# Paired value products: the order of TensorE's work in two attention stages of a two-block kernel

## The chip, the cores and the metric

The kernel runs on 1 core of one Trainium2 chip (trn2). The metric is device time in microseconds (us), of one launch; lower is better. The time before is the median of three runs.

## The reference, cut to what matters

The program computes two transformer blocks for one sequence of 512 tokens of width 1024 (and 256 context tokens) in float32. The change touches the softmax attention of the second block's two layers, called even and odd here. Both use heads of 64 columns, taken in pairs.

```python
def softmax_attend(q, k, v, mask=None, sink=None):
    s = jnp.einsum('bqhgd,bkhd->bhgqk', q, k).astype(jnp.float32) * (Dh ** -0.5)
    ...
        p = jax.nn.softmax(s, axis=-1)
    o = jnp.einsum('bhgqk,bkhd->bqhgd', p.astype(v.dtype), v)

# even: every block of 128 queries attends to all 512 + 256 keys; the context's queries to 256
b_l = blocked_dense_attention(q_l, jnp.concatenate([k_l, k_c], axis=1), jnp.concatenate([v_l, v_c], axis=1))
b_c = softmax_attend(q_c, k_c, v_c)
# odd: a band of 128 keys to either side (2 or 3 blocks of 128) and the 256 context keys, with a sink
```

## The kernel before, in words

The kernel is a list of stages. Within a stage each engine has its own instruction stream; behind each stage all engines meet (line 3017), so the next stage starts when the last one is done. Every matmul works on float32 operands and shows as two instructions and two weight loads in the profile.

`PairAttention` (line 623) is the stage of attention. It is built three times; the first (first block, width 512) is not changed, the even one (width 768) and the odd one (width 640) are. A unit is one block of 128 queries for two heads at once. A pack is the units of one head pair: in the even stage packs alternate between 4 units over 768 keys (6 tiles of 128) and 2 context units over 256 keys (2 tiles), 24 units in 8 packs. In the odd stage each of 8 packs has units over 512, 640, 640 and 512 keys, 32 units.

The work is software-pipelined in rounds. In round i, in this order of each engine's queue:

- TensorE makes the scores of unit i (line 748, 64 rows by 128 columns of the array in use), then transposes the probabilities of unit i-1 into PSUM in groups of up to four tiles (line 769, 128*128), then, where unit i-2 ended a pack, transposes that pack's reciprocals (line 778), then multiplies the turned probabilities of unit i-2 with the values (line 794, 128*64, the two heads in turn) into PSUM bank 7.
- VectorE adds the bias to the scores of unit i and takes the row extreme (line 878, one instruction per head, each with a short read of its accumulator), which moves the scores out of PSUM; where unit i-3 ended a pack, it scales that pack's output (line 901); it copies its share of the turned probabilities of unit i-1 from PSUM (line 367); where unit i-1 ended a pack, it makes the reciprocals (lines 919 and 929).
- ScalarE takes the exponential of unit i (line 812, per head), copies its share of the turned probabilities (line 365), and where unit i-2 ended a pack copies the pack's output out of bank 7 (line 827).

What is buffered how: scores have one buffer in both changed stages (`sbufs` is 1): three PSUM banks that hold both heads, so the scores of unit i+1 wait for both reads of unit i. Probabilities (`Pb`) and turned probabilities (`PT`) have two, by the parity of the unit; a copy into `PT` of unit j waits until the value products of unit j-2 are done. Transposes rotate through four PSUM banks (`tbanks` is 4). The output bank 7 has one buffer, a pack long.

```python
if j >= 2:
    eng.wait_ge(self.k.out_full.sem, self.av + j - 1)
```

Of the kernel before, what the change touches and what calls it, by code (L numbers as in the profile page):

```python
# [24 lines left out]
D = 1024  # L25
# [3 lines left out]
NT = ST + CT  # L29
# [17 lines left out]
OD_W = 1024 + 256  # L47
# [66 lines left out]
class Tally:  # L114

    def __init__(self, sem):
        self.sem, self.total = sem, 0
# [504 lines left out]
class PairAttention(Stage):  # L623
# [4 lines left out]

    def __init__(self, k, packs, width, off_p, off_t, sbufs, tbanks, recips, loads=None, side=None):
        super().__init__(k)
        self.packs, self.loads, self.sbufs, self.side, self.recips = packs, loads or [], sbufs, side, recips
        self.Pb = k.T[:, off_p:off_p + 4 * width].rearrange("p (b h n) -> p b h n", b=2, h=2)
        self.PT = k.T[:, off_t:off_t + 4 * width].rearrange("p (b h n) -> p b h n", b=2, h=2)
        self.units = [(pi, ui, u) for pi, pk in enumerate(packs) for ui, u in enumerate(pk["units"])]
        self.ends = {}
        for n, (pi, ui, u) in enumerate(self.units):
            self.ends[pi] = n

        owners, self.chunks, self.rb = [], [[] for _ in self.units], {}
        turn = 0
        for i in range(len(self.units) + 3):
            j = i - 1
            if 0 <= j < len(self.units):
                u = self.units[j][2]
                nb = len(u["values"])
                if nb > 4 and u["n"] == width:
                    pieces = [(g // nb, g % nb, min(4, 2 * nb - g)) for g in range(0, 2 * nb, 4)]
                else:  # L650
                    pieces = [(h, b0, bn) for h in range(2) for b0, bn in self.pieces(u)]
                for h, b0, bn in pieces:
                    self.chunks[j].append((len(owners), h, b0, bn))
                    owners.append("act" if turn % 2 else "dve")
                    turn += 1
            j = i - 2
            if 0 <= j < len(self.units) and self.ends[self.units[j][0]] == j:
                self.rb[self.units[j][0]] = len(owners)
                owners.append("dve")
        self.wide, self.width = width > 512, width  # L660
        self.t = Banks(k, owners, 3 if self.wide else 2, tbanks)
        n, m = len(self.units), len(packs)
        self.s_full = k.scores_full.reserve(2 * n)
        spills = [self.wide and u["n"] > 512 for _, _, u in self.units]
        self.spills = [sum(spills[:i + 1]) for i in range(n)]
        self.spill = k.scores_spilled.reserve(sum(spills))
        self.s_top = k.scores_topped.reserve(2 * n)
        self.p_done = k.probs_done.reserve(2 * n)
        self.av = k.out_full.reserve(n)
        self.o_out = k.out_taken.reserve(m)  # L670
        self.rd = k.recips_done.reserve(m)
        self.es = k.sinks_done.reserve(2 * m if packs[0]["sink"] is not None else 0)
        self.mul = k.packs_scaled.reserve(m)
        self.add = k.packs_added.reserve(sum(not pk["first"] for pk in packs))
        self.extra, x = {}, 0
        for pi, pk in enumerate(packs):
            if not pk["first"]:
                self.extra[pi] = x
                x += 1
        if self.loads:  # L680
            self.b_landed = [k.bias_landed[q].reserve(32 * ((len(self.loads) + 1 - q) // 2)) for q in range(2)]
            self.b_used = k.bias_used.reserve(len(self.loads))

    @staticmethod
    def pieces(u):
# [40 lines left out]
    def tensor(self, pe):  # L726
        k, N = self.k, len(self.units)
        for i in range(N + 3):
# [26 lines left out]
            j = i - 1  # L755
            if 0 <= j < N:
                u = self.units[j][2]
                for c, h, b0, bn in self.chunks[j]:
# [9 lines left out]
                            src = self.Pb[:, j % 2, of, at * P:(at + 1) * P]  # L768
                            last = pe.transpose(self.t.bank(c)[:, b * P:(b + 1) * P], src, k.ident[:, :])  # L769
                    self.t.filled(last)  # L770
            j = i - 2
            if self.ended(j) is not None:
                pi = self.units[j][0]
                pe.wait_ge(k.recips_done.sem, self.rd + pi + 1)
                r = self.rb[pi]
                self.t.may_fill(pe, r)
                for a in range(self.packs[pi]["tiles"]):
                    last = pe.transpose(self.t.bank(r)[:, a * P:(a + 1) * P], self.recips[:, a * P:(a + 1) * P], k.ident[:, :])
                self.t.filled(last)
            if 0 <= j < N:  # L780
                pi, ui, u = self.units[j]
                for c, h, b0, bn in self.chunks[j]:
                    self.t.taken(pe, c)
                if ui == 0 and pi >= 1:
                    pe.wait_ge(k.out_taken.sem, self.o_out + pi)
                if u["cmp"]:
                    for h in range(2):
                        last = pe.matmul(k.ps[64 * h:64 * h + 64, 7, 0:SEQ], u["values"][0](h),
                                         self.PT[0:NCMP, j % 2, h, 0:SEQ], start=True, stop=True)
                else:  # L790
                    nb = len(u["values"])
                    for b, v in enumerate(u["values"]):
                        for h in range(2):
                            last = pe.matmul(k.ps[64 * h:64 * h + 64, 7, ui * P:(ui + 1) * P], v(h),  # L794
                                             self.PT[:, j % 2, h, b * P:(b + 1) * P], start=(b == 0), stop=(b == nb - 1))
                last.then_inc(k.out_full.sem, 1)
# [1833 lines left out]
def two_blocks(nc, A, C, out, scratch):  # L2630
    ctx = ExitStack()
    with ctx:
        k = K()
# [60 lines left out]
        T = k.T  # L2694
# [115 lines left out]
        add = stages.append  # L2810
# [25 lines left out]
        def cols_of(ts):  # L2836
            return slice(ts[0] * P, (ts[-1] + 1) * P)
# [47 lines left out]
        packs, loads = [], []  # L2885
# [34 lines left out]
        def mod_sets(l, w, both):  # L2920
            m = (0, 3)[w]

            def col(buf, r, at):
                return lambda c: buf[:, at + c, r:r + 1]

            def gcol(r):
                return lambda c: k.mg[:, l, w, r, c:c + 1]
            sets = [(seq, gcol(0), col(k.mc[:, l], 0, m * DK))]
            return sets + ([(ctxt, gcol(1), col(k.mc[:, l], 1, m * DK))] if both else [])

        away = scratch["away"].rearrange("(t p) n -> p t n", p=P)
# [7 lines left out]
        def gated_take(gates):  # L2939
            def fn(eng, name, ch, t, c0, cn, ps):  # L2940
                g = gates[:, 0 if t < ST else 1, c0:c0 + cn]
                x = k.X[:, t, c0:c0 + cn]
                ch.wait()
                ch.step(eng.tensor_tensor(k.gtmp[:, 0:cn], ps, g, ALU.mult))
                ch.wait()
                ch.step(eng.tensor_tensor(x, x, k.gtmp[:, 0:cn], ALU.add))
                return eng.drain()
            return fn

        def gate_loads(l, m, n, to=None):  # L2950
            return [((k.gatebc if to is None else to)[:, r, :], bc(scratch["mods"], D, (l * 2 + r) * 6144 + m * D)) for r in range(n)]
# [23 lines left out]
        packs = []  # L2975
        for rr in range(4):
            for ts, lo, kt in ((seq, 0, allt), (ctxt, SEQ, ctxt)):
# [2 lines left out]
                           keys=[(lambda h, lo=lo, n=n: ekT[64 * h:64 * h + 64, 768 - n:768], n)], bias=None,  # L2980
                           values=[lambda h, t=t: ze[:, t, EVV + h * HD:EVV + (h + 1) * HD] for t in kt]) for i in ts]
                packs.append(dict(units=us, tiles=len(ts), first=True, out=k.HT[:, 4 + rr, cols_of(ts)], gate=None, sink=None))
        add(Together(k, Load(k, [(k.X[:, :, :], away)]), PairAttention(k, packs, 768, 3840, 6912, 1, 4, T[:, 10752:11264])))
        add(Together(k, Loading(k, gate_loads(0, 2, 2)),
                     Linear(k, hT, DK, A["ev_w_out_2"][0], D, allt, gated_take(k.gatebc), ["dve"] * 12,
                            norm=mod_sets(0, 1, True))))
# [10 lines left out]
        packs = []  # L2997
        for rr in range(8):
            us = []
            for i in seq:  # L3000
# [7 lines left out]
                               values=[lambda h, t=t: zo[:, t, OV + h * HD:OV + (h + 1) * HD] for t in vt]))  # L3008
            packs.append(dict(units=us, tiles=ST, first=True, out=k.HT[:, rr, 0:SEQ], gate=None,
                              sink=lambda h, rr=rr: k.sink[:, 8 * h + rr:8 * h + rr + 1], sinks=k.sink[:, rr:rr + 9:8]))  # L3010
        add(PairAttention(k, packs, 640, 4864, 7424, 1, 4, k.Z[:, NT * OD_W + D:NT * OD_W + D + 512]))
        add(Linear(k, hT, DK, A["od_w_out_2"][0], D, seq, gated_take(oddgate), ["dve"] * 8, norm=mod_sets(1, 1, False)))
        moe(1, seq, out[0])

# [114 lines left out]
```

## Time and profile before

| | |
|---|---|
| median of 3 runs | 2231.73 us (2230.83 to 2232.33) |
| the profiled execution's own time | 2235.64 us |
| its span, first to last instruction | 2233.8 us |
| mean granted TensorE clock | 0.952 of full |
| busy: TensorE (PE), its weight loads (PEld), VectorE (DVE), ScalarE (ACT), GpSimd (POOL) | 91%, 48%, 45%, 28%, 8% |
| the two changed stages | 1156 to about 1253 us, 1785 to about 1905 us |

How to read the profile's rows: times are from the span's start. A row of the page's groups gives line, engine, operation, output<-input, shapes, count, then busy time and mean ns of one, then the engine's idle time ahead of them and what ended most of it. A row of a timeline is start, length in us, engine, line, operation, output<-input and count of instructions merged, with the idle time before it and who ended it in brackets; "issue" means that the engine waited for nothing that the profile shows. A row of busy time by stretch gives the stretch, its length, then each engine's busy time with the number of instructions, the granted TensorE clock, the share of the DMA engines and GB/s. The ends of PE's matmuls are modelled, so starts of instructions are the sure thing there.

### The profile page before, as it was taken

To read this page: it belongs to the slowest core of one execution; us is meant where nothing else is said; L and a number is where in the kernel's file an instruction comes from. 1 tells how busy PE (TensorE), PEld (TensorE's weight loads), DVE (VectorE), ACT (ScalarE), POOL (GpSimd) and SP (SyncE) were. 2 spreads that over 40 slices of the span, in tenths; PEclk is the share of its full clock that TensorE was granted. 3 is DMA by queue.
4 is the path that set the end of the run, shared out by engine and by line. 5 is a ranking of instruction groups with operands and counts; after the bars stand their busy time and mean duration, and the time that the engine had idled before them with its cause. 6 is when DMAs were issued, how large, how long until landed. Compare 5 with 4: busy or idle time off the path is not lost.

```text
span 2233.8 us, 25799 instructions
## 1 busy us (share of the span) xinstructions
PE 2030.3 (91%) x9702; PEld 1064.6 (48%) x9702; DVE 996.5 (45%) x1803; ACT 620.6 (28%) x1183; POOL 183.4 (8%) x222
## 2 busy tenths in 40 slices
PE   7999999999999998999989995999929799959994
PEld 4555664444444444556467544333316388433331
DVE  2002761578775003577456335323243677252333
ACT  2003651100000002323146213334332166133441
POOL 3000110011110000122000001000020000010001
PEclk9999999999999999999999996999968899969997
DMA  9333001577663313102110007687661100067994
GB/s 282 106 76 132 30 11 48 197 264 245 235 246 137 127 37 129 46 3 75 38 57 1 20 0 276 237 307 290 231 226 60 38 2 2 0 247 280 348 341 152
DMA packets 103864, 311.58 MB, mean 139 GB/s; under 512 B 8839, under 2 KB 42791, under 8 KB 85312
## 3 DMA queue, kind: packets, MB, share of 16 engines
q1 hardware_dynamic: 73360, 178.50, 22.9%
q0 software_dynamic: 22576, 103.09, 13.1%
q10 hardware_dynamic: 7808, 28.35, 3.2%
q8 instruction: 80, 1.31, 0.2%
q14 instruction: 40, 0.33, 0.0%
HBM read 280.47 MB, written 34.68 MB: 141 GB/s over the span
## 4 chain that ended last, share of the span: by engine, by line
PE 80%; DVE 7%; issue 6%; PEld 3%; DMA 2%; ACT 1%; PEldq 0%; DVEq 0%; POOLq 0%; POOL 0%; ACTq 0%; SPq 0%
PE ps L2599 14%; PE ps L2338 10%; PE ps L304 8%; PE ps L329 8%; PE ps L1619 6%; PE ps L748 5%; PE ps L2320 5%; PE ps L794 4%; PE ps L769 4%; PE ps L1464 3%; PE ps L1595 2%; PE ps L2306 2%; PEld ps L1310 2%; PE ps L499 1%; PE ps L1310 1%
## 5 line engine op out<-in xcount | busy, mean ns | idle before, releaser
L2599 PE MATMUL ps<-wide 128*128 128x512 f32 x704 | 308.1, 597 | 2.3 <-issue 1.3
L2338 PE MATMUL ps<-wide,Z 128*64 x576 | 259.7, 604 | 3.5 <-DVE Z L2432 3.5
L2339 PE MATMUL ps<-T,Z 128*64 128x512 f32 x576 | 259.7, 604 | 0.0
L2599 PEld LDWEIGHTS ps<-wide 128*128 128x128 f32 x704 | 133.2, 191 | 173.3 <-issue 171.9
L812 ACT ACTIVATE T<-T,nm 128x128 f32<-128x128 f32 (+5 forms) x208 | 139.8, 673 | 101.0 <-DVE nm L878 101.0
L2338 PEld LDWEIGHTS ps<-wide,Z 128*64 128x64 f32 x576 | 77.1, 139 | 157.5 <-issue 157.5
L1619 PE MATMUL ps<-wide 128*128 128x512 f32 (+1 forms) x384 | 149.9, 547 | 0.5 <-issue 0.5
L2320 PE MATMUL ps<-wide,Z 128*64 x288 | 132.9, 605 | 4.4 <-ACT Z L2393 4.4
L2321 PE MATMUL ps<-Z 128*64 128x512 f32 x288 | 133.0, 604 | 0.0
L1081 DVE SCALAR_TENSOR_TENSOR Z<-Z,wide 128x2048 f32<-128x2048 f32 x56 | 131.6, 2350 | 2.8
L748 PE MATMUL ps<-T 64*128 64x256 f32 (+1 forms) x864 | 112.4, 378 | 11.6 <-DVE nm L878 9.2
L1310 PE MATMUL ps<-wide 128*128 128x512 f32 x256 | 113.6, 602 | 2.0 <-issue 1.1
L365 ACT ACTIVATE T<-ps 128x512 f32<-128x512 f32 (+4 forms) x155 | 74.1, 495 | 138.1 <-PE ps L1310 110.0
L769 PE MATMUL ps<-ident,T 128*128 128x128 f32 x752 | 108.3, 285 | 1.5 <-ACT T L812 1.2
L304 PE MATMUL ps<-wide 128*128 128x512 f32 x224 | 100.3, 610 | 6.7 <-POOLq L3017 3.9
L1619 PEld LDWEIGHTS ps<-wide 128*128 128x128 f32 x384 | 72.7, 193 | 69.3 <-issue 65.6
L794 PE MATMUL ps<-T,Z 128*64 128x128 f32 x1504 | 105.1, 280 | 0.2 <-ACT wide L827 0.2
L367 DVE COPY T<-ps 128x512 f32<-128x512 f32 (+3 forms) x129 | 73.5, 579 | 59.7 <-PE ps L1310 48.7
L2911 DVE TENSOR_TENSOR X<-ps,X 128x512 f32<-128x512 f32 x16 | 11.1, 691 | 196.6 <-PE ps L304 103.7
L329 PE MATMUL ps<-wide 128*128 128x512 f32 x224 | 97.1, 593 | 0.3
L748 PEld LDWEIGHTS ps<-T 64*128 64x128 f32 x864 | 78.3, 187 | 38.8 <-DVE nm L878 15.5
L2468 DVE TENSOR_TENSOR Z<-ps,Z 128x256 f32<-128x256 f32 x36 | 15.3, 425 | 179.5 <-ACT Z L2403 179.5
(358 smaller groups left out, 2853.6 us busy)
## 6 DMA issues: line engine op xcount, KB each, us to landing
wide<-in_experts SPq DMA_DIRECT2D x96, 1024.0 KB, 6.9
Z<-in_mod_w POOLq DMA_DIRECT2D x32, 1024.0 KB, 5.2
moe_out<-Z ACTq DMA_DIRECT2D x36, 512.0 KB, 4.2
X<-in_mod_w POOLq DMA_DIRECT2D x16, 1024.0 KB, 5.3
wide<-in_w_gate SPq DMA_DIRECT2D x22, 512.0 KB, 5.2
wide<-in_w_up SPq DMA_DIRECT2D x22, 512.0 KB, 6.7
wide<-in_w_in SPq DMA_DIRECT2D x10, 1024.0 KB, 9.5
wide<-in_w_down SPq DMA_DIRECT2D x10, 1024.0 KB, 5.2
```

The costliest lines, as they stand in the source:

```text
L304: last = pe.matmul(self.banks.bank(u0 + i)[0:self.rows, 0:cn], self.lhs(k0 + c, t), w[:, c, :], start=(k0 + c == 0), stop=(k0 + c == self. ...
L329: last = pe.matmul(self.banks.bank(u0 + i)[:, 0:cn], self.lhs(k0 + c, t), w[:, c, :], start=(k0 + c == 0), stop=(k0 + c == self.nk - 1))
L748: last = pe.matmul(self.S(i, h)[:, at:at + m], u["q"](h), keys, start=True, stop=True)
L769: last = pe.transpose(self.t.bank(c)[:, b * P:(b + 1) * P], src, k.ident[:, :])
L794: last = pe.matmul(k.ps[64 * h:64 * h + 64, 7, ui * P:(ui + 1) * P], v(h), self.PT[:, j % 2, h, b * P:(b + 1) * P], start=(b == 0), stop=( ...
L812: act.activation(p, p, ACT.Exp, scale=-1.0, bias=k.nm[:, pi % 2, c:c + 1], accum_out=k.den[:, pi % 2, c:c + 1]).then_inc(k.probs_done.sem, 1)
L1310: last = pe.matmul(self.banks.bank(u), w, k.HT[:, c, 0:SEQ], start=(c == 0), stop=(c == DK - 1))
L1619: last = pe.matmul(self.lin.bank(u)[:, 0:cn], k.HT[:, c, t * P:(t + 1) * P], w[:, c % 4, :], start=(c == 0), stop=(c == DK - 1))
L2320: pe.matmul(ps[low, 5 + hf, :], mo.hidT[:, p, c, low], w.columns(e, 2, at), start=(c == 0), stop=(c == 1))
L2338: pe.matmul(ps[low, p, :], mo.xT[:, p, c, low], w.columns(e, j, at), start=(c == 0), stop=(c == DK - 1))
L2339: last = pe.matmul(ps[high, p, :], mo.xT[:, p, c, high], mo.wgu[:, p, j, at:at + 512], start=(c == 0), stop=(c == DK - 1))
L2599: last = pe.matmul(self.gu.bank(u)[:, 0:self.n], w, self.rhs(c), start=(c == 0), stop=(c == DK - 1))
```

## The change

Value products are no longer made one unit per round. In even rounds there are none; in odd rounds i TensorE makes those of units i-3 and i-2, one behind the other, behind the transposes of unit i-1 and of the reciprocals. A new method `outputs(i)` names the units. Only the even and the odd stage of the second block ask for it (`paired=True`). VectorE's and ScalarE's streams stay as they are; their waits count the same semaphores.

```diff
-    def __init__(self, k, packs, width, off_p, off_t, sbufs, tbanks, recips, loads=None, side=None):
+    def __init__(self, k, packs, width, off_p, off_t, sbufs, tbanks, recips, loads=None, side=None, paired=False):
...
-            j = i - 2
-            if 0 <= j < len(self.units) and self.ends[self.units[j][0]] == j:
-                self.rb[self.units[j][0]] = len(owners)
-                owners.append("dve")
+            for j in self.outputs(i):
+                if self.ends[self.units[j][0]] == j:
+                    self.rb[self.units[j][0]] = len(owners)
+                    owners.append("dve")
...
+    def outputs(self, i):
+
+        js = (i - 2,) if not self.paired else (i - 3, i - 2) if i % 2 else ()
+        return [j for j in js if 0 <= j < len(self.units)]
...
-            j = i - 2
-            if self.ended(j) is not None:
+            for j in self.outputs(i):
+                if self.ended(j) is None:
+                    continue
                 pi = self.units[j][0]
                 pe.wait_ge(k.recips_done.sem, self.rd + pi + 1)
...
-            if 0 <= j < N:
+            for j in self.outputs(i):
                 pi, ui, u = self.units[j]
                 for c, h, b0, bn in self.chunks[j]:
                     self.t.taken(pe, c)
...
-        add(Together(k, Load(k, [(k.X[:, :, :], away)]), PairAttention(k, packs, 768, 3840, 6912, 1, 4, T[:, 10752:11264])))
+        add(Together(k, Load(k, [(k.X[:, :, :], away)]), PairAttention(k, packs, 768, 3840, 6912, 1, 4, T[:, 10752:11264], paired=True)))
...
-        add(PairAttention(k, packs, 640, 4864, 7424, 1, 4, k.Z[:, NT * OD_W + D:NT * OD_W + D + 512]))
+        add(PairAttention(k, packs, 640, 4864, 7424, 1, 4, k.Z[:, NT * OD_W + D:NT * OD_W + D + 512], paired=True))
```

## Rows read from the trace of the kernel before

**Rows 1.** The page's costliest groups: scores, and VectorE's copies.

```profile
L748 PE MATMUL ps<-T 64*128 64x256 f32 (+1 forms) x864 | 112.4, 378 | 11.6 <-DVE nm L878 9.2
...
L367 DVE COPY T<-ps 128x512 f32<-128x512 f32 (+3 forms) x129 | 73.5, 579 | 59.7 <-PE ps L1310 48.7
```

**Rows 2.** Busy time by stretch: PE, PEld, DVE, ACT, POOL; clock, DMA.

```profile
1156.00:1250.00 94.00, 88.94 (x910) 71.14 (x910) 61.22 (x150) 58.18 (x136) 0.89 (x1) 0.98 0.10 35
1785.00:1903.00 118.00, 115.79 (x1242) 98.83 (x1244) 83.19 (x207) 75.20 (x184) 0.00 (x0) 1.00 0.01 2
```

**Rows 3.** Timeline, even stage: a full round, and a join of equal shapes.

```profile
1222.75 0.42 PEld L769 LDWEIGHTS ps<-ident,T 128*128 128x128 f32 x4 [0.33 <-issue]
...
1223.14 0.47 PEld L778 LDWEIGHTS ps<-ident,T 128*128 128x128 f32 x4
...
1232.51 1.16 PEld L748 LDWEIGHTS ps<-T 64*128 64x128 f32 x12 [0.17 <-issue]
...
1234.01 1.29 PEld L769 LDWEIGHTS ps<-ident,T 128*128 128x128 f32 x12 [0.33 <-issue]
...
1235.47 1.29 PEld L794 LDWEIGHTS ps<-T,Z 128*64 128x64 f32 x24 [0.17 <-issue]
...
1236.93 1.16 PEld L748 LDWEIGHTS ps<-T 64*128 64x128 f32 x12 [0.17 <-issue]
```

**Rows 4.** Timeline, even stage: first unit of a long pack.

```profile
1225.24 1.16 PEld L748 LDWEIGHTS ps<-T 64*128 64x128 f32 x12 [0.17 <-issue]
...
1227.32 0.42 PEld L794 LDWEIGHTS ps<-T,Z 128*64 128x64 f32 x8 [0.17 <-issue]
...
1227.73 0.95 DVE L878 CUSTOM_DVE_ANT_0 T<-ps,T 128x768 f32<-128x768 f32 x1
...
1228.75 1.16 PEld L748 LDWEIGHTS ps<-T 64*128 64x128 f32 x12 [1.01 <-DVE nm L878]
```

**Rows 5.** Timeline, odd stage: starts of rounds, and VectorE's second read.

```profile
1787.77 1.27 PEld L748 LDWEIGHTS ps<-T 64*128 64x128 f32 x12 [1.84 <-DVE nm L878]
...
1791.02 1.27 PEld L748 LDWEIGHTS ps<-T 64*128 64x128 f32 x12 [0.61 <-DVE nm L878]
...
1798.23 0.96 PEld L748 LDWEIGHTS ps<-T 64*128 64x128 f32 x10 [0.17 <-issue]
...
1799.31 0.85 PEld L769 LDWEIGHTS ps<-ident,T 128*128 128x128 f32 x8
...
1800.78 0.08 DVE L878 DVE_READ_ACCUMULATOR2_ANT nm<- 128x1 f32 x1
...
1801.58 1.27 PEld L748 LDWEIGHTS ps<-T 64*128 64x128 f32 x12 [0.17 <-issue]
...
1805.45 1.27 PEld L748 LDWEIGHTS ps<-T 64*128 64x128 f32 x12 [0.17 <-issue]
...
1809.11 0.96 PEld L748 LDWEIGHTS ps<-T 64*128 64x128 f32 x10 [0.17 <-issue]
```

**Rows 6.** Timeline, even stage: the round of a first context unit.

```profile
1218.57 0.30 PEld L748 LDWEIGHTS ps<-T 64*128 64x128 f32 x4 [0.17 <-issue]
...
1219.20 1.29 PEld L769 LDWEIGHTS ps<-ident,T 128*128 128x128 f32 x12 [0.33 <-issue]
...
1222.12 0.30 PEld L748 LDWEIGHTS ps<-T 64*128 64x128 f32 x4 [0.17 <-issue]
```

**Rows 7.** Timeline: scores straight behind transposes, at the even stage's start.

```profile
1164.04 1.29 PEld L748 LDWEIGHTS ps<-T 64*128 64x128 f32 x12 [0.33 <-issue]
```

**Rows 8.** Timeline: the ends of the even and the odd stage.

```profile
1250.62 0.20 PEld L778 LDWEIGHTS ps<-ident,T 128*128 128x128 f32 x2 [1.33 <-DVE T L929]
...
1900.58 1.07 PEld L794 LDWEIGHTS ps<-T,Z 128*64 128x64 f32 x20 [0.17 <-issue]
```

**Rows 9.** PE by stretch at the even stage's start: busy, clock, DMA.

```profile
1156.00:1160.00 4.00, 1.92 (x16) 1.00 0.49 118
1160.00:1164.00 4.00, 4.00 (x24) 0.62 1.02 421
```

More of the change, by code:

```diff
@@ L636, in __init__ @@
         self.units = [(pi, ui, u) for pi, pk in enumerate(packs) for ui, u in enumerate(pk["units"])]
-        self.ends = {}
+        self.paired, self.ends = paired, {}
         for n, (pi, ui, u) in enumerate(self.units):
```

## The prediction, made before the changed kernel ran

> **What bounds the kernel now.** I read the page first, for the engines' shares and the groups of instructions, and it says that TensorE (PE) is the busy engine and that the score products of line 748 are the ones it idles in front of, for a release by VectorE [rows 1]. That row mixes three attention stages; only two are changed. Then I read busy time by stretch: in the even attention (1156 to 1250 us) PE is busy 88.94 of 94 us, in the odd one (1785 to 1903 us) 115.79 of 118 us [rows 2]. So in both stages PE sets the pace and has little slack: a change in order can pay only by what lies between its instructions. Then I read the stages' timelines, PE's weight loads and what the other engines do beside them, because starts of successive phases give their pace directly.
>
> One round is scores of unit i (line 748), transposes of unit i-1 (769), value products of unit i-2 (794). In a full even round the phases start at 1232.51, 1234.01, 1235.47 and 1236.93 [rows 3]: 1.50 + 1.46 + 1.46 = 4.42 us. The 24 value instructions load for 1.29 us, 53.5 ns each, and then 0.17 us pass before the next phase; the same 0.17 us stands before the value phase. It belongs to the change of the shape in which the array is used (64*128, 128*128, 128*64) and not to a wait: where four score transposes are followed by the four of the reciprocals, of the same shape and behind waits too, the second group starts at 1223.14, 0.39 us after 1222.75, and no idle time stands before it [rows 3].
>
> The second thing to see is the loop that has no second buffer. Scores lie in one set of PSUM banks, so scores of unit i+1 wait until VectorE has read both heads of unit i (line 878). Where little PE work is between, PE stands: scores start at 1225.24, VectorE's second read starts at 1227.73, and the next scores start at 1228.75 after 1.01 us idle [rows 4]. So scores to scores take at least 3.51 us for 768 keys. For 640 keys the same wait shows 1787.77 to 1791.02, 3.25 us; for 512 keys VectorE has read both heads at 1800.78 + 0.08, which is 2.63 us after the scores' start at 1798.23, and the step into PE is 0.05 more: 2.68 us [rows 5].
>
> **The change, part by part.** No instruction is added or taken away. Units come in even numbers per pack (4 and 2 in the even stage, 4 in the odd), so pairs never straddle packs, and the transposes of the reciprocals keep their round. What moves is the value phase of every even unit: out of the even round e, into the odd round after it, in front of the other one. Per pair there are two effects.
>
> Odd round: longer by the moved products, without a join of its own, since value products follow value products in the same shape. 24, 20, 16 or 8 instructions at 53.5 ns are 1.28, 1.07, 0.85 or 0.43 us. A value phase that cost 1.46 us with its join thus costs 1.28: the join's 0.17 is what the change saves. No row shows two value phases in a row; the bounds of a join between them are 0 (as between the two groups of transposes, [rows 3]) and 0.17 us (as at every change of shape). I take 0, because that row too has one shape, other data and waits in between.
>
> Even round: scores, transposes, then at once the next scores. Their distance becomes the larger of PE's work and the loop through VectorE. The old value phase was what covered that loop. Pair by pair:
>
> Even stage, second pair of a long pack: 4.42 us becomes 3.51 (PE's own work is 2.96), -0.91, and +1.28 behind: +0.37, four times (the first pair of the stage's first pack has no value products in its even round and stays).
> Even stage, context pair: scores are short (1218.57 to 1219.20, 0.63 us), then 1.46 of transposes, so 2.09 in place of 3.55 (to 1222.12), and the loop for 256 keys, with two reads of a third of the length, I take to be shorter than that [rows 6]. -1.46 + 1.28 = -0.18, four times. Only here is the join from transposes to scores bare, priced at 0.17. At full clock no row shows it; behind the stretch at a low clock it is 0.33 us [rows 7]. Bounds 0 and 0.33 us, 4 times: 0.7 us either way; 0.17 is the value of the other two joins around value products.
> Even stage, first pair of a later long pack: the even round is 3.51 us already, held by VectorE, and the 8 value instructions lay under that wait [rows 4]. Moved, they save nothing and cost 0.43 behind: +0.43, three times.
> Sum: 4 x 0.37 - 4 x 0.18 + 3 x 0.43 = +2.1 us.
>
> Odd stage, units 2 and 3 of a pack: 1805.45 to 1809.11, 3.66 us, becomes 3.25; -0.41 + 0.85 = +0.44, eight times. Units 0 and 1 of a pack: 1798.23 to 1801.58, 3.35, becomes 2.68; -0.67 + 1.07 = +0.40, seven times [rows 5]. Sum +6.3 us.
>
> Ends of the stages: the last reciprocals are transposed only when VectorE has made them (PE stood 1.33 us for it in the even stage) [rows 8]. Before, the last but one value phase was done ahead of that wait; now it comes behind. Even stage: 8 instructions, +0.43. Odd stage: 20 instructions at 1900.58 hid the wait whole; between 0 and 1.07 us, I take 0.6, near the middle, as part of that wait is the copy behind the last probabilities, which now come earlier. Sum +1.0.
>
> What else is moved past what: copies of an even unit (lines 365, 367) must wait until the value products two units before have read their buffer. These now run after the transposes, not a round earlier. The copies wait in VectorE's and ScalarE's queues; what stands behind them there is VectorE's next read of scores, the head of the loop. It isn't late: behind the first value phase PE has the second one and the next scores, at least 0.85 + 0.17 + 1.08 us by [rows 5], against two copies of some 0.58 us, the mean of their group [rows 1]. Cost 0; without this cover it is the third rival. No DMA is issued by these steps except the load at the even stage's start, whose issue isn't moved. The wait for a pack's output copy gets slack. Nothing else hides the two stages: all engines meet behind each, so a longer stage goes through in full.
>
> Total +2.1 + 6.3 + 1.0 = +9.4 us, made against the profiled execution's 2235.64 us (span 2233.8): 2245.0. That execution lies 3.9 us above the median of the runs, 2231.73; on the median, 2241.1. The bounds: a join between the two value phases after all, 28 x 0.17 = +4.8; ends and bare join, -1.3 to +1.2; the loops read 0.1 us off in 19 rounds, 1.9 either way.
>
> On the shape changes, the Trainium skill's "TensorEngine Tiling (Array Packing)", section Key Properties, says that changing the tiling mode drains TensorE while another tile of the same mode doesn't. The trace agrees with 0.17 us at each change and nothing in the same mode [rows 3]. Counting by this rule alone, six changes per two rounds become five and the kernel would be faster, at the time of the first rival below; by the rows of the loop it isn't.
>
> **The rivals.**
> *The joins pay and nothing stands (ends on the other side).* If next scores didn't wait in even rounds, each pair would save 0.17 us: -4.8 us, 2226.9. It decides from the point where the loop through VectorE is no longer than scores and transposes, 2.96 us for 768 keys. Against it: the loops of 3.51 and 3.25 us are read where PE visibly stood [rows 4, 5], and nothing in the change shortens them. 0.06.
> *Less than reckoned, within 0.2%.* That bound is 4.5 us, about what a measurement of this kernel can tell from no change. The pairs come out at half: loops read too long by 0.2 us in all 19 waiting rounds (-3.8) and ends for nothing (-1.0): +4.6, 2236. 0.11.
> *Copies late.* If an even unit's copies hold up the next read or a transpose bank, it costs up to a copy, 0.58 us, in each of 28 pairs: +16, total +25.6, 2257; at a third of them +5.4, 2246.5. Against: the cover of 2.10 us above. For: VectorE's scaling of a pack's output stands in the same rounds, and in the odd stage the bank of the second transpose group comes free just as it is wanted. 0.05.
> *The clock falls in the new waits.* At the even stage's start PE was busy 1.92 of 4.00 us, and in the next 4 us the granted clock was 0.62 of full, so in part at the 1.2 GHz level [rows 9]. The longest new wait, at the first pair of each later long pack, leaves 2.08 us of work in 3.51. Before, there is one value phase more in it, and the pace around it is that of full clock [rows 4]. A fall as at the start takes (1 - 0.62) x 4 = 1.5 us of PE's time; at three places +4.6, total +14.0, 2245.7. 0.08.
> The Trainium skill's "TensorE: Matmul & The Clock Gate", section "A second HAM failure mode: psum-queue depth-cycling", says that short idles between groups of matmuls that cycle through PSUM can set the clock swinging. By it this last rival would hold at its price or above; the pace of the full rounds [rows 3] doesn't show such a swing.
>
> **How the numbers follow.** The forecast has 0.70: 2241.1, its own range 2237 to 2246 by the bounds above. With the low rival at 2236 and clock and mild copies at 2246 and 2247, the range is 2235.5 to 2247; outside lie no change at all, a gain, and late copies in most pairs. Slower by over 0.2% (above 2236.2): the forecast, the clock, the copies, 0.83. Within: the low rival, 0.11. Faster: the first rival, 0.06.
>
> **What would show it.** In the changed profile the value products of two units stand as 48, 36 or 16 instructions with no idle time in the middle and at 53.5 ns each; the scores behind a transposes phase show PE idle on VectorE of some 0.5 to 0.6 us, 1.4 at the pack starts; a round pair takes 9.2 us in place of 8.84, a pack of the odd stage 15.3 in place of 14.43. PE's busy time in the two stages hardly changes while the stages grow by 2.5 and 6.9 us; nothing else in the kernel moves. I am wrong if the even rounds take less than the loop, if the middle join costs as much as any other, if scores' reads start late, or if the granted clock of either stage falls.

## The result, and the profile after

The changed kernel takes 2246.68 us in the median of four executions (2242.63 to 2246.79) against 2232.03 us before (2230.83 to 2232.51): ratio 1.0055, 95% interval 1.0036 to 1.0074. By the ratio it is slower by 12.3 us, between 8 and 16.5; the two medians lie 14.6 apart. The profiled execution is the lowest of the four, 2242.63 us with a span of 2240.9.

Whole-kernel times of this program scatter by more than they did in the first runs: beside the first four experiments below the kernel before came out between 2223.39 and 2238.02 us in twenty executions. So the account is made on the two stages, each read in the one profiled execution from its first scores to the first matmul of the stage behind it. "Falls" means that the granted TensorE clock is below full in some of the first 15 us of the even stage.

| trace | even stage, us | granted clock at its start | odd stage, us |
|---|---|---|---|
| before | 96.77 | falls | 120.15 |
| changed | 98.51 | stays up | 128.03 |

First the busy time by stretch, in the columns of [rows 2]:

```profile
1156.00:1250.00 94.00, 84.58 (x896) 68.76 (x892) 60.81 (x149) 59.12 (x136) 0.10 (x1) 1.00 0.09 35
1785.00:1903.00 118.00, 107.85 (x1154) 93.12 (x1154) 80.24 (x196) 73.47 (x176) 0.00 (x0) 1.00 0.01 1
```

PE, which was busy 115.79 of 118 us in the odd stretch [rows 2], is busy 107.85. It isn't slower at its work, it stands. The waits of the odd stage, in total us, times and longest, say for whom:

```profile
PEld ps L753 <- DVE nm L884: 14.0, 17, 1.8
...
DVE T L367 <- PE ps L800: 10.1, 15, 1.1
```

In the changed file the scores are line 753, VectorE's read 884, the transposes 774, the reciprocals' 784 and the value products 800. Before, PE's weight loads waited for the reads twice in this stage, at its start; now 17 times. The timeline of PE's weight loads in the even stage, where [rows 3, 4, 6] stood:

```profile
1185.56 1.16 PEld L753 LDWEIGHTS ps<-T 64*128 64x128 f32 x12 [0.17 <-issue]
1187.06 1.29 PEld L774 LDWEIGHTS ps<-ident,T 128*128 128x128 f32 x12 [0.33 <-issue]
1189.07 1.16 PEld L753 LDWEIGHTS ps<-T 64*128 64x128 f32 x12 [0.72 <-DVE nm L884]
1190.57 1.29 PEld L774 LDWEIGHTS ps<-ident,T 128*128 128x128 f32 x12 [0.33 <-issue]
1192.03 2.60 PEld L800 LDWEIGHTS ps<-T,Z 128*64 128x64 f32 x48 [0.17 <-issue]
1194.80 0.30 PEld L753 LDWEIGHTS ps<-T 64*128 64x128 f32 x4 [0.17 <-issue]
1195.43 1.29 PEld L774 LDWEIGHTS ps<-ident,T 128*128 128x128 f32 x12 [0.33 <-issue]
1196.89 0.30 PEld L753 LDWEIGHTS ps<-T 64*128 64x128 f32 x4 [0.17 <-issue]
...
1201.32 1.16 PEld L753 LDWEIGHTS ps<-T 64*128 64x128 f32 x12 [0.17 <-issue]
...
1204.83 1.17 PEld L753 LDWEIGHTS ps<-T 64*128 64x128 f32 x12 [1.59 <-DVE nm L884]
```

The reader is to see four things. The 48 value instructions of two units load in 2.60 us with nothing between them, 54.2 ns each: the join in the middle is gone. From 1185.56 to 1189.07 scores follow scores after 3.51 us, the loop of [rows 4], although PE's own work there ends 0.55 us earlier. The context round has become 2.09 us (1194.80 to 1196.89), with the bare join from transposes to scores at 0.17. And the wait at a pack's start has grown from 1.01 to 1.59 us, because the eight value instructions that lay under it are gone from there.

The odd stage, where [rows 5] stood:

```profile
1798.76 0.96 PEld L753 LDWEIGHTS ps<-T 64*128 64x128 f32 x10 [0.17 <-issue]
...
1801.44 1.27 PEld L753 LDWEIGHTS ps<-T 64*128 64x128 f32 x12 [0.75 <-DVE nm L884]
...
1806.41 1.27 PEld L753 LDWEIGHTS ps<-T 64*128 64x128 f32 x12 [0.17 <-issue]
...
1809.66 0.96 PEld L753 LDWEIGHTS ps<-T 64*128 64x128 f32 x10 [0.79 <-DVE nm L884]
1810.74 1.13 PEld L774 LDWEIGHTS ps<-ident,T 128*128 128x128 f32 x10
1812.04 1.95 PEld L800 LDWEIGHTS ps<-T,Z 128*64 128x64 f32 x36 [0.17 <-issue]
1814.15 0.96 PEld L753 LDWEIGHTS ps<-T 64*128 64x128 f32 x10 [0.17 <-issue]
```

Even rounds of 2.68 and 3.25 us, odd rounds of 4.97 and 4.49: a pack takes 15.39 us, where it took 14.43 or 14.44. The ends of the two stages, where [rows 8] stood:

```profile
1250.86 0.20 PEld L784 LDWEIGHTS ps<-ident,T 128*128 128x128 f32 x2 [2.18 <-DVE T L935]
1251.23 0.85 PEld L800 LDWEIGHTS ps<-T,Z 128*64 128x64 f32 x16 [0.17 <-issue]
...
1906.44 0.85 PEld L774 LDWEIGHTS ps<-ident,T 128*128 128x128 f32 x8 [0.17 <-issue]
1908.66 0.42 PEld L784 LDWEIGHTS ps<-ident,Z 128*128 128x128 f32 x4 [1.36 <-DVE Z L935]
1909.24 1.95 PEld L800 LDWEIGHTS ps<-T,Z 128*64 128x64 f32 x36 [0.17 <-issue]
```

Nothing covers the reciprocals any more: 1.36 us of standing in the odd stage where there was none, and 2.18 in place of 1.33 in the even one.

### The profile page after: what moved, and what is told of

Its sections match the earlier page's. It is cut to its first block, busy times and chain, and to the rows that moved or that the text cites. A ratio compares the mean times of both kernels' runs of the same rounds, so it can differ in the third digit from the quotient of the medians.

```text
span 2240.9 us, 25799 instructions
## 1 busy us (share of the span) xinstructions
PE 2023.3 (90%) x9702; PEld 1063.0 (47%) x9702; DVE 997.9 (45%) x1803; ACT 622.7 (28%) x1183; POOL 182.8 (8%) x222
## 4 chain that ended last, share of the span: by engine, by line
PE 78%; DVE 8%; issue 7%; PEld 3%; DMA 2%; ACT 2%; PEldq 0%; POOL 0%; DVEq 0%; POOLq 0%; ACTq 0%; SPq 0%
PE ps L2605 14%; PE ps L2344 10%; PE ps L304 8%; PE ps L329 8%; PE ps L1625 6%; PE ps L753 5%; PE ps L2326 5%; PE ps L800 4%; PE ps L1470 3%; PE ps L774 3%; PE ps L1601 2%; PE ps L2312 2%; PEld ps L1316 2%; DVE T L884 1%; PE ps L1316 1%
## 5 line engine op out<-in xcount | busy, mean ns | idle before, releaser
L800 PE MATMUL ps<-T,Z 128*64 128x128 f32 x1504 | 99.1, 278 | 0.0
```

## The experiments

In all, ten kernels ran. The table has what the texts below quote; totals are medians, and each kernel ran beside executions of the kernel before on the same chip. Stage lengths are those of the one profiled execution of each kernel, and "falls" or "up" is again the granted clock in the first 15 us of its even stage. The ratio is to the kernel before, with its 95% interval.

| run | total, us | ratio | even, us | clock | odd, us |
|---|---|---|---|---|---|
| after_again | 2246.13 | 1.0056 (1.0034 to 1.0078) | 100.62 | falls | 128.03 |
| even_only | 2237.55 | 1.0014 (1.0000 to 1.0029) | 98.52 | up | 120.16 |
| odd_only | 2241.83 | 1.0034 (1.0019 to 1.0050) | 95.76 | up | 128.05 |
| paired_early | 2259.79 | 1.0117 (1.0096 to 1.0138) | 108.70 | falls | 136.49 |
| paired_apart | 2247.57 | 1.0073 (1.0041 to 1.0105) | 100.76 | falls | 128.92 |
| half_moved | 2237.21 | 1.0012 (0.9997 to 1.0027) | 97.63 | falls | 120.84 |
| before_half | 2226.57 | 0.9973 (0.9961 to 0.9986) | 92.27 | up | 118.72 |
| paired_half | 2229.57 | 0.9984 (0.9967 to 1.0001) | 93.90 | up | 117.86 |
| pair_context | 2231.87 | 1.0000 (0.9985 to 1.0015) | 96.19 | falls | 120.18 |
| fill_start | 2227.28 | 0.9987 (0.9974 to 0.9999) | 94.03 | up | 120.15 |

The median of the kernel before was 2233.62 us beside the first four, 2232.96 beside the next four and 2232.85 beside the last two.

**Where the time is: the changed kernel again, and each stage alone.** The first is the changed file as it stands; the others drop one flag each.

```diff
-        add(PairAttention(k, packs, 640, ..., paired=True))     # even_only
+        add(PairAttention(k, packs, 640, ...))
...
-        add(Together(k, Load(...), PairAttention(k, packs, 768, ..., paired=True)))     # odd_only
+        add(Together(k, Load(...), PairAttention(k, packs, 768, ...)))
```

> The changed kernel once more, unchanged. Theory (the uncovered loop through VectorE): the even stage takes 98.5 us from its first scores to the next stage's first matmul, the odd stage 128.0 us, as in its first trace; whole kernel 8 to 11 us above the kernel before. Rival (something outside the two stages, such as the granted clock of other stages, carries part of the 14.6 us between the medians): the total stays at 14 us or more above, and the stages that the change doesn't touch are together 4 us longer than before, at a lower granted clock.

> Only the even stage pairs its value products. Theory: even stage 98.5 us, odd stage 120.1 us as before; total +2 to +3 us against before. Rival (cost sits outside the stages): total up by more than 5 us.

> Only the odd stage pairs its value products. Theory: odd stage 128.0 us in place of 120.1, even stage as before, 96 to 97 us; total +7 to +9 us. Rival (cost sits outside the stages): total above +11 us, or the same as even_only.

The odd stage came out as 128.03 and 128.05 us wherever it is paired and 120.15 to 120.18 where it isn't: +7.9 us. The even stage is 98.51 and 98.52 us paired against 95.76 unpaired, with the clock up: +2.8. Totals rose by 3.9 and 8.2 us for the stages alone and 12.5 for both: they add up within their intervals, and two of them lie above what was expected (3.9 us for 2 to 3, 12.5 for 8 to 11). The rival in after_again is not refuted by its total alone, 12.5 us with an interval of 7.6 to 17.4, but it also asked for 4 us more in the stages that the change doesn't touch. The span less the two stages is 2016.9 us before, 2014.4 and 2016.0 in the two traces of the changed kernel, 2019.5 in even_only and 2016.2 in odd_only: with both stages paired it is no longer than before. Some of these stages take one of a few lengths in either order (the one in front of the even stage's last preparation 258.5 or 260.2 us, an earlier one 322.5 to 324.9).

after_again also missed its even stage: 100.62 us, not 98.5. Its busy time and clock by stretch, PE alone, above those of the changed kernel's first trace:

```profile
1160.00:1164.00 4.00, 3.73 (x22) 0.69 1.01 407
1164.00:1168.00 4.00, 3.83 (x28) 0.89 0.71 290
```

```profile
1160.00:1164.00 4.00, 3.74 (x30) 1.00 1.02 418
1164.00:1168.00 4.00, 3.51 (x31) 1.00 0.30 123
```

The fall at the stage's start, which the trace of the kernel before shows as well [rows 9], costs 1.0 us in either order: from the stage's first scores to those of the second long pack it is 23.91 us here against 22.89 in the changed kernel's first trace, and 23.66 before against 22.64 in odd_only. The other 1.1 us of after_again lie at the stage's end, where the clock fell once more, behind the wait for the last reciprocals:

```profile
1250.96 0.66 PE L774 MATMUL ps<-ident,T 128*128 128x128 f32 x4
1253.57 0.65 PE L784 MATMUL ps<-ident,T 128*128 128x128 f32 x2 [1.95 <-DVE T L935]
1254.15 1.98 PE L800 MATMUL ps<-T,Z 128*64 128x128 f32 x16
```

Its weight loads waited 2.18 us there, as in the first trace, but the sixteen value products took 1.98 us in place of 1.09, at a granted clock of 0.50 from 1254 to 1256 us, the 1.2 GHz level; from the last transposes to the next stage it is 6.31 us in place of 5.22. Five traces have this longer wait. The clock fell ahead of the last value products in two of them, after_again and paired_half below; in the seven traces where the wait is 1.33 or 1.55 us it did not. That the longer wait brings the fall is not shown by so few. With the clock alike, then, the even stage is longer by 2.8 us, and by 3.9 where it also falls at the end.

**Shortening the loop: scores of head 0 ahead of the second read.**

```diff
                 if i >= self.sbufs:
-                    pe.wait_ge(k.scores_topped.sem, self.s_top + 2 * (i - self.sbufs + 1))
+                    pe.wait_ge(k.scores_topped.sem, self.s_top + 2 * (i - self.sbufs + 1) - self.wide)
...
+                    if self.wide:
+                        for bank, keys, at, m in self.score_pieces(u, 0):
+                            if bank == 0:
+                                pe.matmul(self.S(i, 0)[:, at:at + m], u["q"](0), keys, start=True, stop=True)
+                        if i >= self.sbufs:
+                            pe.wait_ge(k.scores_topped.sem, self.s_top + 2 * (i - self.sbufs + 1))
...
+                            if self.wide and not h and bank == 0:
+                                continue
```

> The changed kernel, but the scores of head 0 that lie in the first PSUM bank (up to 512 keys, 0.43 us of matmul) start when VectorE has read head 0 alone; the rest waits for both heads as before. Nothing is left out. Theory (the loop is what costs): each of the 19 newly waiting rounds gets up to 0.43 us back, so does the round at each of the three pack starts: even stage 98.5 - 7 x 0.43 = 95.5 us, odd stage 128.0 - 15 x 0.43 = 121.6 us, total within 2 us of the kernel before. Rival (it isn't the reads but the copies or the banks that hold PE): no change against the changed kernel, even 98.5 and odd 128.0 us.

This missed both ways: the total went up by another 14 us. The weight loads of two rounds at a pack's start, in its trace (line 749 is head 0's early part, 761 the rest):

```profile
1185.71 0.73 PEld L749 LDWEIGHTS ps<-T 64*128 64x128 f32 x4 [0.17 <-issue]
1186.25 0.73 PEld L761 LDWEIGHTS ps<-T 64*128 64x128 f32 x6
1187.39 0.29 PEld L761 LDWEIGHTS ps<-T 64*128 64x128 f32 x2 [0.41 <-issue]
1188.01 0.42 PEld L782 LDWEIGHTS ps<-ident,T 128*128 128x128 f32 x4 [0.33 <-issue]
1189.14 0.73 PEld L749 LDWEIGHTS ps<-T 64*128 64x128 f32 x4 [0.71 <-DVE nm L892]
1190.02 1.17 PEld L761 LDWEIGHTS ps<-T 64*128 64x128 f32 x8 [0.15 <-DVE nm L892]
1191.51 0.53 PEld L782 LDWEIGHTS ps<-ident,T 128*128 128x128 f32 x5 [0.33 <-issue]
```

PE does start earlier behind the first read. But the scores now take 2.37 us (1189.14 to 1191.51), and 2.30 us (1185.71 to 1188.01) even where they wait for no read, where twelve instructions with the heads in turn took 1.50. The two heads use different 64 rows of the array, and their instructions overlap where they alternate; here four of head 0 stand by themselves at the front and four of head 1 behind. In part PE also stands: 0.41 us pass ahead of the last two, head 1's piece in the PSUM bank that head 0's last piece has just written, for which the kernel has a wait of its own (`scores_spilled`), and the edit moved the two closer together. How the loss divides between the two is not shown. The edit changed more than the loop and so says nothing for or against it. It was replaced by the next two.

**The loop made short, in both orders.** VectorE reads and ScalarE exponentiates half of each row; the other half is left out, so the output is another.

```diff
+                        w = n // 2 if self.wide else n
...
-                        dve.tensor_tensor_reduce(out=self.Pb[:, i % 2, h, 0:n], in0=self.S(i, h),
+                        dve.tensor_tensor_reduce(out=self.Pb[:, i % 2, h, 0:w], in0=self.S(i, h)[:, 0:w],
...
-                        p, c = self.Pb[:, i % 2, h, 0:n], 2 * ui + h
+                        p, c = self.Pb[:, i % 2, h, 0:n // 2 if self.wide else n], 2 * ui + h
```

> The kernel before, with VectorE's read of scores and ScalarE's exponential on half of each row in the two stages; the other half of the keys is left out of extreme, sum and exponential, so the output is another. Base for paired_half. Theory: the loop for 768 keys falls from 3.51 to about 2.65 us, which takes the standing away at the starts: even stage 91.6 us, odd stage 118.7 us.

> The changed kernel with the same half rows left out as in before_half. Theory (loop shorter than scores and transposes, so only the joins are left): against before_half the odd stage is shorter by 15 x 0.17 less 0.6 at its end, 1.9 us, the even one about equal (+0.2). Rival (not the reads but copies or banks hold PE): still some 8 us longer than before_half in the odd stage.

With the loop short, pairing pays in the odd stage, 117.86 against 118.72 us. The sign is the one forecast, the size half of the 1.9 us: a pack gains 0.26 us where 0.34 was expected, and the end costs 1.0 us instead of 0.6 (6.60 us from the last transposes to the next stage, against 5.57). One pack in the trace of paired_half:

```profile
1823.94 0.96 PEld L753 LDWEIGHTS ps<-T 64*128 64x128 f32 x10 [0.17 <-issue]
...
1826.09 1.27 PEld L753 LDWEIGHTS ps<-T 64*128 64x128 f32 x12 [0.22 <-DVE nm L885]
...
1833.69 0.96 PEld L753 LDWEIGHTS ps<-T 64*128 64x128 f32 x10 [0.17 <-DVE nm L885]
...
1838.12 0.96 PEld L753 LDWEIGHTS ps<-T 64*128 64x128 f32 x10 [0.17 <-issue]
```

14.18 us a pack, against 14.44 in before_half (1822.71 to 1837.15), -0.26; two joins are 0.34, and 0.05 of it still stands at 1826.09. So the waits of the changed kernel were the reads. The copies hold nothing: VectorE's waits for value products ahead of them are longer here than in the changed kernel, 19.0 us in the odd stage against 10.1, and the pairing pays all the same. In the even stage paired_half is 1.63 us longer, not 0.2: its double packs, a long and a context one, cost +0.13 each (22.11 against 21.98 us), because at a long pack's start PE still stands for the reads, 0.79 us, and moved products save nothing there. Its first double pack is 0.3 us shorter. The rest is at the end, 6.30 us against 4.77: behind the wait for the reciprocals (2.18 us) the weight loads of the last sixteen value instructions took 1.58 us, where they took 0.85 in the changed kernel, and the granted clock is 0.50, the 1.2 GHz level:

```profile
1248.00:1252.00 4.00, 2.86 (x19) 0.50 0.00 0
```

**The cover given back.** The even round keeps the first half of its value products.

```diff
+            if self.paired and i % 2 == 0 and 0 <= i - 2 < N:
+                self.values(pe, i - 2, 0, (len(self.units[i - 2][2]["values"]) + 1) // 2)
...
+            for j in self.outputs(i):
+                self.values(pe, j, (len(self.units[j][2]["values"]) + 1) // 2 if self.paired and j == i - 3 else 0)
```

> The changed kernel, but the even round keeps the first half of its value products (3 of 6 or 5 key tiles, 2 of 4, 1 of 2); only the second half moves to the odd round. Nothing is left out. Theory (what costs is that the loop through VectorE loses its cover): the half left, 0.4 to 0.6 us and its join, covers it; joins are as many as before the change. Even stage 96.6 us with the clock up at its start (95.8 in the old order), odd stage 120.6 us (120.15). Rival (pairing costs by late copies of even units, whose buffer is still read in the odd round): close to the changed kernel, 98.5 and 128.0 us.

```profile
1821.27 1.27 PEld L753 LDWEIGHTS ps<-T 64*128 64x128 f32 x12 [0.17 <-issue]
1822.66 1.07 PEld L774 LDWEIGHTS ps<-ident,T 128*128 128x128 f32 x10
1823.90 0.42 PEld L807 LDWEIGHTS ps<-T,Z 128*64 128x64 f32 x8 [0.17 <-issue]
1824.52 0.96 PEld L753 LDWEIGHTS ps<-T 64*128 64x128 f32 x10 [0.20 <-DVE nm L892]
```

The odd stage fell from 128.03 to 120.84 us (120.6 expected) though the even units' products still end one round late. Eight instructions under the loop shrink the wait from 0.79 to 0.20 us. The even stage, 97.63 with the clock falling at its start, is 0.86 above the old order's 96.77, as expected 0.8. Giving the cover back gives the time back, with the joins as many as in the old order. The copies' waits shrink here too, VectorE's for value products in the odd stage from 10.1 to 3.3 us, so this kernel alone would not rule them out as the cause. paired_half does, and so does the length of the loops in the changed kernel: 3.25 us for 640 keys is what the odd stage took before, where no copy waited for value products.

**The join by itself.** In odd rounds the held value phase goes ahead of the transposes.

```diff
+            for j in self.outputs(i)[:-1]:
+                self.values(pe, j)
             j = i - 1
             if 0 <= j < N:
                 u = self.units[j][2]
...
+            for j in self.outputs(i)[-1:]:
+                self.values(pe, j)
```

> The changed kernel, but in odd rounds the held value phase stands ahead of the transposes, so the two value phases are no longer neighbours; rounds and cover are the same. Theory (a join of shapes costs 0.17 us and two value phases in a row save one): one join more per pair, 12 in the even and 16 in the odd stage, less what the value phase that again precedes the last reciprocals hides: even stage 98.5 + 2.0 - 0.4 = 100.1 us, odd stage 128.0 + 2.7 - 0.9 = 129.8 us. Rival (neighbourhood saves nothing): 98.1 and 127.1 us.

The odd stage became 128.92 us: +0.9 against the changed kernel where 1.8 was expected and the rival had -0.9. A pack took 15.64 us (1819.84 to 1835.48) against 15.39, so a pair costs 0.125 us more and not 0.17: with the transposes a phase later, the 0.06 us that the second group of transposes waits for its bank (1.13 us at 1810.74 above, 1.07 without) is gone. That the gap is a wait for the bank is my reading: the profile names no wait there, but VectorE's copy out of that bank ends just ahead of it. Up to the last transposes the stage is 1.9 us longer, and its end 1.0 shorter. In the even stage the clock fell at the start, at 1.0 us, so its 100.76 us compares with 98.5 + 1.0 = 99.5: +1.2 us where 1.6 was expected (100.1 for 98.5). From one second context unit to the next a double pack takes 23.92 us (1201.46 to 1225.38) against 23.47 (1173.42 to 1196.89), 0.45 for three joins. With the bank's 0.06 us taken into account, a join is about 0.15 us in both stages where 0.17 was read.

**Only where the even round's loop is covered.** In the even stage, the value products of each long pack's third unit are held for the next round; nothing else is, and the odd stage isn't paired.

```diff
-        js = (i - 2,) if not self.paired else (i - 3, i - 2) if i % 2 else ()
-        return [j for j in js if 0 <= j < len(self.units)]
+        def held(j):
+            return self.paired and j % 2 == 0 and 0 <= j < len(self.units) and j % 6 == 2
+        js = [j for j in (i - 3, i - 2) if 0 <= j < len(self.units)]
+        return [j for j in js if (j == i - 3) == held(j)]
```

> Pairing only where the even round's loop is short: in the even stage, the round of the first context unit, four times; all other rounds as before the change. Theory: the join goes and nothing waits, 4 x 0.18 = 0.7 us less than the old order's even stage, so 95.1 us with the clock up at its start, 96.1 us without; odd stage 120.15 us. Rival (a pairing always costs): even stage above 95.8 us.

The even stage took 96.19 us with the clock falling at its start, against 96.77: -0.6 us, and the odd one didn't move. A double pack's pace, at full clock, says the same: 22.63 against 22.77 us. The pairing pays here, by an amount that no total shows (ratio 1.0000).

**Work put under the wait that was there before.** The old order, except that a long pack's last value products wait one round.

```diff
+            if i >= 3 and self.waits(i - 3):
+                self.values(pe, i - 3)
             j = i - 1
             if 0 <= j < N:
...
+    def waits(self, j):
+        return self.width == 768 and j % 6 == 3 and j + 3 < len(self.units)
```

> The old order, but the value products of a long pack's last unit (24 instructions, 1.28 us) wait one round and are made between the scores and the transposes of the next long pack's first unit, where PE stood 0.8 us on VectorE; three places. Theory (the uncovered loop is the only loss, so work moved under it is free): each place goes from 4.97 us (1223.78 to 1228.75) to 4.2, even stage 95.8 - 2.4 = 93.4 us with the clock up at its start; odd stage 120.15; total -2 us, below what the runs can tell. Rival (the copy of the pack's output, which the next value products wait for, is late and gives it back): even stage 95.5 us or more.

```profile
1218.94 1.16 PEld L748 LDWEIGHTS ps<-T 64*128 64x128 f32 x12 [0.17 <-DVE nm L890]
1220.43 1.29 PEld L805 LDWEIGHTS ps<-T,Z 128*64 128x64 f32 x24 [0.33 <-issue]
1221.89 0.42 PEld L771 LDWEIGHTS ps<-ident,T 128*128 128x128 f32 x4 [0.17 <-issue]
1222.72 0.45 PEld L805 LDWEIGHTS ps<-T,Z 128*64 128x64 f32 x8 [0.41 <-issue]
1222.76 0.66 PE L805 MATMUL ps<-T,Z 128*64 128x128 f32 x8 [0.20 <-ACT wide L839]
1223.34 1.16 PEld L748 LDWEIGHTS ps<-T 64*128 64x128 f32 x12 [0.17 <-issue]
```

The place takes 4.40 us where 4.2 was expected and 4.97 stood before. The 0.2 us is the rival's: the next pack's value products start after 0.41 us of idle weight loads in place of 0.17, and PE's row names ScalarE's copy of the pack's output. The even stage is 94.03 against 95.76 us, both with the clock up: -1.7 of the -2.4 expected. Its total is 2227.28 us, ratio 0.9987 (0.9974 to 0.9999). That interval barely clears 1, among ten kernels, and 0.13% is 2.9 us, more than the stage gave: the total alone would not show the gain, the stage does.

## Why the prediction was right or wrong

*The direction and the mechanism.* Slower, by the uncovered loop, as forecast: the waits stand where they were put and end with VectorE's reads, and the loops are 3.51, 3.25 and 2.68 us to the hundredth. The time comes back when the loop is covered again (half_moved) or made short (the two half-row kernels). The first rival, a gain of the joins alone, happens only where the loop is short: in the odd stage of the half-row kernels and in the context rounds of pair_context.

*The time.* 2246.68 us is in the range (to 2247.0) and at its edge; the forecast was 2241.1. It is above the forecast's own range, 2237 to 2246, in the stretch that was added for a falling clock and for mildly late copies. Neither happened as described, so that the range held the median is partly luck. The sum was +9.4; the two stages grew by 7.9 and 2.8 us, 10.7, or 11.8 where the clock falls at the even stage's end as in after_again; the medians moved by 12.3 by the ratio. What lies between the stages and the medians, 0.5 to 1.6 us by the ratio and up to 4 by the medians, is inside the interval, and I could show no cause for it.

*The terms that were mis-sized.* All on the low side.
- Units 2 and 3 of an odd pack: +0.52 us (7.74 against 7.22), not +0.44. Of the rest 0.06 is, as I read it, the transposes' bank, which I had named in a rival as coming free just as it is wanted, and priced at nothing.
- Units 0 and 1: +0.43, not +0.40; 36 value instructions took 1.95 us, and 54 ns each, not 53.5.
- The end of the odd stage: 6.61 us from the last transposes to the next stage in place of 5.85, +0.76 for 0.6. With the pairs, 8 x 0.52 + 7 x 0.43 + 0.76 = 7.9, the measured stage.
- The even stage's pairs: +0.40, -0.15 and +0.44 for +0.37, -0.18 and +0.43, and the end +0.45 for +0.43: 4 x 0.40 - 4 x 0.15 + 3 x 0.44 + 0.45 = 2.8 us, also the measured stage.
- The clock in the even stage: the sum compared with a trace in which it had fallen at the stage's start, at 1.0 us, and had no term for a fall at the end, which cost 1.1 us in after_again. The prediction took the first pair of a later long pack for the longest new wait; the wait for the last reciprocals is longer, 2.18 us in place of 1.33.

*The steps that held.* The middle join at 0 (48, 36 and 16 instructions without a gap), the bare join from transposes to scores at 0.17, copies that wait for value products without cost: VectorE waited 10.1 us in the odd stage for them before copying, and the loops got no longer by it. The clock rival didn't happen at its place: from 1180 to 1250 us the granted clock of the even stage is 1.00, with 2.08 us of work in 3.51. The swing by short idles, for which the prediction named the Trainium skill's "TensorE: Matmul & The Clock Gate", section "A second HAM failure mode: psum-queue depth-cycling", wasn't seen there, as was held likelier. But one sign of being wrong did come up, a fall within a changed stage, at the end of after_again's.

*Two readings that were off without changing the sum.* "0.17 us at each change" holds into and out of the value phase and from transposes to scores; from scores to transposes [rows 3] show 0.33 us, and in the odd stage [rows 5] it is 0.12 (1799.31 behind 1798.23 + 0.96). And the idle times to look for were given as 0.5 to 0.6 and 1.4 us; they show as 0.72 to 0.79 and 1.59, because the profile's idle holds the join's 0.17 too.

*What I said of PE's busy time* was true in amount and misleading as a check: it is nearly the same work, but in a fixed stretch of 118 us it reads 7.9 us less.

## What to carry to other kernels

Before work is moved away from between a producer and its next turn, measure the loop that it covers: start to start with nothing in between, taken from a place where the engine visibly stands, a pack's start or a stage's start. A join of array shapes is worth 0.15 to 0.17 us here; the cover it was traded for was worth 0.55 to 0.62 us each time. The same reading tells where a wait has room for moved work, and there the move pays (fill_start).

## What the runs showed of the hardware that was not expected

- A fall of the granted clock at the even stage's start cost 1.0 us in either order. Behind a wait of 2.18 us at the stage's end it fell in two traces of five, at 1.1 us in after_again.
- Untouched stages took one of a few lengths, 1.5 to 2.4 us apart, from execution to execution, so a change of this size is read from its own stages.
